# Recurrent mixer: pools, output gates and memory keys in another order

**Trace summary.** How to read it: one execution, slowest core, us unless ns; L and a number is a source line. 1 busy time by engine, 2 the same in 40 slices (tenths; PEclk the granted TensorE clock), 3 DMA queues, 4 the chain that set the end, 5 groups by cost and what they waited for, 6 DMA issues and landing times.

```text
span 3251.3 us, 39618 instructions
## 1 busy us (share of the span) xinstructions
PE 3215.4 (99%) x14786; PEld 2634.3 (81%) x14786; DVE 1699.0 (52%) x2490; ACT 1161.2 (36%) x1840; POOL 0.2 (0%) x4
## 2 busy tenths in 40 slices
PE   9999999999999999999999999999999999999998
PEld 7777777788888888888887888888888888788887
DVE  6564455564544555346655554345443675465443
ACT  5663555542222222233533322232222344332221
POOL 0000000000000000000000000000000000000000
PEclk9999999999999999999999999999999999999999
DMA  4333323232222222232321222322223223132222
GB/s 145 101 94 98 97 99 104 74 121 97 97 97 97 97 97 97 97 107 78 117 85 63 93 97 97 97 97 97 97 97 112 86 91 111 46 104 96 95 96 89
DMA packets 90696, 313.32 MB, mean 96 GB/s; under 512 B 10192, under 2 KB 12624, under 8 KB 90192
## 3 DMA queue, kind: packets, MB, share of 16 engines
q1 hardware_dynamic: 83376, 294.69, 27.3%
q10 hardware_dynamic: 7200, 16.97, 1.7%
HBM read 309.52 MB, written 2.10 MB: 96 GB/s over the span
## 4 chain that ended last, share of the span: by engine, by line
PE 95%; DVE 2%; ACT 1%; issue 1%; DMA 0%; SPq 0%; DVEq 0%; ACTq 0%
PE ps L1086 29%; PE ps L1088 29%; PE ps L1087 29%; PE ps L1273 1%; PE ps L1357 1%; PE ps L1262 1%; PE ps L1162 1%; PE ps L1251 1%; PE ps L1305 0%; PE ps L1288 0%; PE ps L1370 0%; PE ps L1254 0%; PE ps L1309 0%; PE ps L1394 0%; DMA raw<-in_weights 0%
## 5 line engine op out<-in xcount | busy, mean ns | idle before, releaser
L1086 PE MATMUL ps<-x_hi,whi 128*128 128x512 f32 x2400 | 945.0, 394 | 0.0
L1088 PE MATMUL ps<-x_hi,wlo 128*128 128x512 f32 x2400 | 934.7, 389 | 0.0
L1087 PE MATMUL ps<-x_lo,whi 128*128 128x512 f32 x2400 | 934.0, 389 | 0.0
L1411 ACT ACTIVATE whi<-raw 128x1024 fp32r<-128x1024 f32 (+1 forms) x555 | 583.1, 1053 | 903.5 <-DMA raw<-in_weights 901.0
L1695 DVE TENSOR_TENSOR wlo<-raw,whi 128x1024 fp32r<-128x1024 f32 x553 | 675.4, 1223 | 427.7 <-ACT whi L1411 418.8
L1086 PEld LDWEIGHTS ps<-x_hi,whi 128*128 128x128 f32 x2400 | 450.6, 188 | 97.6 <-issue 3.9
L1087 PEld LDWEIGHTS ps<-x_lo,whi 128*128 128x128 f32 x2400 | 450.7, 188 | 94.2 <-issue 2.4
L1088 PEld LDWEIGHTS ps<-x_hi,wlo 128*128 128x128 f32 x2400 | 450.4, 188 | 94.5
L1086 PE MATMUL ps<-h_hi,whi 128*128 128x512 f32 (+1 forms) x902 | 346.4, 384 | 0.0
L1088 PE MATMUL ps<-h_hi,wlo 128*128 128x512 f32 (+1 forms) x902 | 346.2, 384 | 0.0
L1087 PE MATMUL ps<-h_lo,whi 128*128 128x512 f32 (+1 forms) x902 | 346.2, 384 | 0.0
(11 more groups left out here) (288 smaller groups left out, 3311.1 us busy)
## 6 DMA issues: line engine op xcount, KB each, us to landing
raw<-in_weights SPq DMA_DIRECT2D x553, 512.0 KB, 3.2
bias<-in_biasB ACTq DMA_DIRECT2D x16, 384.0 KB, 3.2
bias<-in_biasA ACTq DMA_DIRECT2D x16, 256.0 KB, 3.0
mem_raw<-in_mem ACTq DMA_DIRECT2D x3, 1024.0 KB, 7.3
x_res<-in_x SPq DMA_DIRECT2D x8, 256.0 KB, 7.0
x_res<-in_x ACTq DMA_DIRECT2D x8, 256.0 KB, 3.2
out_x<-x_res SPq DMA_DIRECT2D x16, 128.0 KB, 1.8
raw<-in_weights SPq DMA_DIRECT2D x2, 256.0 KB, 4.0
```

Of the source, the lines that this page charges most:

```text
L1086: pe.matmul(out, hi, xhi, start=start, stop=False)
L1087: pe.matmul(out, hi, xlo, start=False, stop=False)
L1088: return pe.matmul(out, lo, xhi, start=False, stop=stop)
L1411: return act.activation(out, in_, ACT.Copy, scale=scale)
```

**Old kernel.**

- time, median of 3 runs: 3252.3 us (3251.94 to 3252.33)
- profiled execution: its time, its span: 3253.08 us, 3251.3 us
- TensorE matmuls busy: 3215.4 us (99%), 14786 instructions
- VectorE busy: 1699.0 us (52%)
- ScalarE busy: 1161.2 us (36%)
- mean granted TensorE clock: 0.997 of full
- share of TensorE in the chain that ended last: 95%

**Task.**

```python
def second_block(x, mem, ...):
    for l in range(2):
        x = x + 0.5 * swiglu(rmsnorm(x, ffn1_norm[l]), ffn1_w1[l], ffn1_w3[l], ffn1_w2[l])
        h = rmsnorm(x, mix_norm[l])
        proj = h @ w_in[l]
        q_a, f_a, i_a, g_a, u_b = jnp.split(proj, splits, axis=-1)      # 4 x 512 columns for 4 heads, 512 for 4 pools
        o_a = hgrn2_mixer(q_a, f_a, i_a, g_a, lb_all[l], hgrn_norm[l])  # gated recurrence over the tokens
        o_b = multiscale_pool(u_b, pool_w[l], pool_scale[l])            # trailing means over 2, 4, 8, 16 frames
        x = x + jnp.concatenate([o_a, o_b], axis=-1) @ w_out[l]
        x = x + mem_cross_attention(rmsnorm(x, xa_norm[l]), rmsnorm(mem, mem_norm[l]), xa_wq[l], xa_wkv[l], xa_wo[l])
        x = x + 0.5 * swiglu(rmsnorm(x, ffn2_norm[l]), ffn2_w1[l], ffn2_w3[l], ffn2_w2[l])
    return rmsnorm(x, final_norm)
```

**Change tried.** In each of the two layers, the columns and pools of pools 3 and 2 move from between the levels of the first head pair (levels 6 to 9) to the layer's first columns, among the value columns of the first pair. The output-gate columns of the first pair (the last two of `first_pair`) move from ahead of level 0 to behind levels 0 and 1, and the `silu` over them with them. The columns of the second pair that stood behind levels 0 to 3, 5, 7 and 9 now stand behind levels 2 to 7 (its gate columns: one beside the heads, one behind level 0 of the second pair), and pool 1 goes behind levels 8 and 9. Memory keys 6 and 7 move from behind levels 0 and 1 of the second pair to behind level 9 of the first. The value parts and the other keys move up accordingly. Pools use two PSUM banks in turn. No matmul, transfer or vector operation is added or removed; only the order changes.

```diff
--- before.py
+++ after.py
@@ -640,18 +640,29 @@
         memload()
 
         first_pair = pair_jobs(0)
-        for k, go in enumerate(first_pair):
+        opening = first_pair[:4] + [lambda: pool_job(3), first_pair[4], lambda: pool_job(2), first_pair[5]]
+        for k, go in enumerate(opening):
             go()
             if k == 3:
                 hprep(0, s.njobs - 1)
+            elif k == 5:
+                pool_rest(3)
             memparts[k]()
         memsum()
-        step("hsilu", l=l, pr=0, need=("evac", s.njobs - 1))
         second_pair = pair_jobs(1)
-        levels(0, [[second_pair[0]], [second_pair[1]], [second_pair[2]], [second_pair[3]],
-                   [lambda: pool_job(1)], [second_pair[4], lambda: pool_rest(1)], [lambda: pool_job(2)],
-                   [second_pair[5], lambda: pool_rest(2)], [lambda: pool_job(3)],
-                   [second_pair[6], lambda: pool_rest(3)]])
+        jk = {}
+        needm = {k: [("ml", (1 + l, k))] for k in range(DC)}
+
+        def key_job(c):
+            nonlocal needm
+            jk[c] = column("xa_wkv_2", l, c, rhs="mem2", n=NM, evac="scalem", dst=("XK", c), need=needm)
+            needm = {}
+
+        def hsilu(pr):
+            step("hsilu", l=l, pr=pr, need=("evac", s.njobs - 1 - pr))
+        levels(0, [[first_pair[6], lambda: pool_rest(2)], [first_pair[7], lambda: hsilu(0)],
+                   [second_pair[0]], [second_pair[1]], [second_pair[2]], [second_pair[3]], [second_pair[4]],
+                   [second_pair[5]], [lambda: pool_job(1)], [lambda: key_job(6), lambda: key_job(7), lambda: pool_rest(1)]])
 
         def between(first):
             evacuated = s.njobs - 2
@@ -662,17 +673,10 @@
             step("poolsum", l=l, g=0)
             hprep(1, evacuated)
         first, second = heads_out(0, between)
-        second_pair[7]()
+        second_pair[6]()
         second[0]()
         pool_rest(0)
         second[1]()
-        jk = {}
-        needm = {k: [("ml", (1 + l, k))] for k in range(DC)}
-
-        def key_job(c):
-            nonlocal needm
-            jk[c] = column("xa_wkv_2", l, c, rhs="mem2", n=NM, evac="scalem", dst=("XK", c), need=needm)
-            needm = {}
 
         x_group = {}
 
@@ -686,20 +690,19 @@
         def keys(*cs):
             return [lambda c=c: key_job(c) for c in cs]
 
-        kv = keys(6, 7) + value_parts(4) + keys(0, 1) + value_parts(0) + keys(2, 3, 4, 5)
-        levels(1, [kv[0:1], [kv[1], second[2]], kv[2:3], kv[3:4],
-                   kv[4:6] + [lambda: step("hsilu", l=l, pr=1, need=("gnorm", (("H", l, 1), 0)))],
-                   kv[6:7], kv[7:8], kv[8:9], kv[9:11], kv[11:12]])
+        kv = value_parts(4) + keys(0, 1) + value_parts(0) + keys(2, 3, 4, 5)
+        levels(1, [second_pair[7:], [kv[0], second[2]], kv[1:2], kv[2:3], kv[3:4], [kv[4], lambda: hsilu(1)],
+                   kv[5:6], kv[6:7], kv[7:9], kv[9:10]])
         def between(first):
-            kv[12]()
+            kv[10]()
             first[0]()
         first, second = heads_out(1, between)
-        kv[13]()
+        kv[11]()
         first[1]()
         second[0]()
-        kv[14]()
+        kv[12]()
         second[1]()
-        kv[15]()
+        kv[13]()
         first[2]()
         norm += 1
         mix_rows = (4, 5, 6, 7, 0, 1, 2, 3)
@@ -1016,8 +1019,7 @@
             return (("S0", "S1"), S) if li % 2 == 0 else (("T0", "T1"), TR)
 
         def pool_bank(g):
-
-            return (("T1", PS[:, 3, :]), ("O", O), ("O", O), ("S0", PS[:, 0, :]))[g]
+            return ("S0", PS[:, 0, :]) if g % 2 else ("T1", PS[:, 3, :])
 
         def turn_slot(a):
```

**Outcome.** New time over old: 1.0021, so close to no change.

The kernel after the change takes 3259.86 us (median of 10 runs, 3258.13 to 3262.18) against 3252.32 us before (10 runs, 3251.03 to 3254.14): a ratio of 1.0021, 95% interval 1.0013 to 1.0029. It is slower by 7.5 us. The profiled execution took 3258.13 us with a span of 3256.3 us, 5.0 us more than the span of before; it is the fastest of the ten.

What follows compares the result with a forecast made beforehand. The prediction took TensorE to bound both recurrent mixers: 12.1 us to win, less 4.6 us of waits in the second pairs and 4.2 us in the openings, saves 3.3 us, perhaps 1 us more: 3248.3 us, between 3243 and 3254.

Steps and rivals of the forecast that it cites:

- Where the time could be won: Second head pairs of both layers: waits and lowered clock of 12.1 us in all, the most the change can win there.
- 4.6 us of waits that stay: Second head pair, before level 3: about 6 us of VectorE work against some 4 us of TensorE work, 2.3 us per layer.
- The sums of pool 3: Opening of each layer: sums end near 1458.0, TensorE wants them at 1455.9; about 2.1 us new wait each, 4.2 us.
- The first step that failed: Opening of each layer: the only new wait counted was for pool 3's sums, about 2.1 us each, 4.2 us in all.
- The second step that failed: Opening of each layer: the forecast sum put 4.2 us of new waits there and no clock drop behind them.
- The slower case of the prediction: Openings: stalls bring 3.6 us clock drop per layer, second pairs win nothing back; 4.2 + 7.2 us added, about 3264 us; slower 0.10.
- some hidden idle time: Opening: VectorE's idle time there might hide part of the new waits, perhaps 1 us more saved.

**Why the prediction was wrong.**

The main cause of the measured outcome: the change makes TensorE wait twice in the opening of each of the two layers (the eight columns ahead of level 0 of the first head pair, and the first one behind it), 2.11 us ahead of a pool's matmul and 1.23 us ahead of a transpose, 6.7 us in all, and the clock falls behind these waits. That costs more than the second head pairs win. The prediction expected 3248.3 us, between 3243 and 3254 us. With the first half of the change alone (pools and output gates) the kernel took 3265.63 us, 12.8 us over the 3252.81 us of before. With the second half alone (keys, gates of the second pair) it took 3247.11 us, 5.7 us under it. With the whole change and two moves of order in the opening, which take away those two waits, it took 3246.93 us, against 3259.86 us of the change as made.

Point by point:

- **Where the time could be won: right in kind, 1.8 us too large.** The prediction read 6.9 us of waits and 5.2 us of lowered clock in the second pairs of the two layers as the most to win, and forecast 4.6 us of waits that stay, 2.3 us ahead of level 3 in each layer. 5.3 us stay (1.41, 0.63 and 0.79 us in layer 0, 2.25 and 0.23 us in layer 1), and the granted clock there rose from 0.91 and 0.96 over 40 us to 1.00. It placed the layer 0 wait ahead of level 3 alone. It has three pieces: for the PSUM bank of the gate column, ahead of level 3, and for the bank of a value part. In layer 1 the forecast place and size are right (2.25 us); that layer 0 comes to a like sum is luck. Against a forecast of 12.1 - 4.6 = 7.5 us, the second half alone measured 5.7 us, and 6.4 us between the profiled executions. Waits and clock were added as if they were apart: about 0.9 us of the lowered clock passed while TensorE was idle anyway, and TensorE's busy time fell by 4.6 and not 5.2 us.
- **The sums of pool 3: right.** The prediction added up VectorE's list behind the preparation and found that the pool's matmul would wait 2.1 us in each layer, from 1455.9 to 1458.0 in layer 0. It waited 2.11 us in both, in layer 0 from 1455.51 to 1457.62; both ends came 0.4 us early. Putting that matmul one column later, with the value columns already next to each other, took the kernel from 3254.26 to 3246.93 us.
- **The first step that failed: the opening was taken to have only that wait.** The prediction followed VectorE's list and not the PSUM banks. The change makes the second value column the last of the eight columns ahead of level 0, and its transpose (each value column is transposed by TensorE into a PSUM bank) is put one column behind it. There it stands behind the sums of the memory's norm, which go into the same bank, and has to wait until VectorE, after a reciprocal of 1.75 us, has read them: 1.23 us in each layer. Before, two gate columns stood between, and the transposes were made before the sums. With the second value column put ahead of pool 2's column, the kernel went from 3259.86 to 3254.26 us. "PSUM — Partial Sum Buffer" of the Trainium skill, in its section "Engine vs sequencer instructions", says that matmuls start and complete in program order. The trace agrees: the pool's matmul at 1480.65 and level 1 at 1481.82 follow the transpose of 1480.18 and not one of them passes it.
- **The second step that failed: no clock was counted behind the new waits.** The sum of the prediction counted the clock in what was to be won and put none behind the new waits. Each of the two moves gave back more than its wait: 5.6 us for 2 x 1.23 = 2.5 us (6.1 us if each kernel is taken against its own runs of before, which differ by 0.5 us), and 7.3 us for 2 x 2.11 = 4.2 us. That is about 3.1 us beyond the waits in each case, and a drop of the clock costs 1.7 us in the rows of the profile. The slower case of the prediction (3264 us) had these drops at 3.6 us in each layer, but only together with second pairs that win nothing back, and gave it one chance in ten.
- **Sum.** Forecast was 12.1 - 4.6 - 4.2 = 3.3 us saved, with some hidden idle time 4.0 us. With the terms that were missing, 2.5 us for the transposes and 3.1 + 3.1 us of clock, it becomes 3.3 - 8.7 = -5.4 us. Measured were -7.5 us; the second half's gain, 5.7 instead of 7.5 us, is the rest within 0.3 us. The clock terms and this gain are differences between the same measured kernels, so that the sum closes says that the parts add up, and is no further proof of the cause.

In the profiled execution of the change the clock reads nearly as in that of before (5.1 us each, of which about 0.9 us of before fell into a wait), and the waits (12.0 against 6.9 us) make up the difference of the spans, 5.0 us. That pair understates the change: the profiled execution of before took 3253.08 us, 0.8 us over its median, and that of after is 1.7 us under its own. The other runs of after lie near 3258.4, 3260.1 and 3262.2 us, in steps of about the 1.7 us of one drop. That they differ by further drops is an inference.

**What to carry to other kernels.**

When independent work is moved to fill gaps, look at the place that it goes to with two lists: what the engine that prepares it has already to do there, and who else uses its PSUM bank in the new order. A small operation of TensorE that waits for one bank holds up everything behind it, and putting it on the other side of one column cost nothing here. And a wait on a busy TensorE is to be priced with the clock drop that may follow it: here the waits of 2.11 us cost on average 1.7 times their length, and those of 1.23 us 2.3 to 2.5 times. The two are not always to be added, as the engine that prepares the work may set the pace: before the change, a drop ahead of level 3 of the second pair in layer 1 only stood in for a longer wait (1.23 us with it, 2.79 us without it).

**What the runs showed of the hardware.**

TensorE's clock can fall to half behind a short wait, and it doesn't always do so behind the same one. In the kernel after the change, the pool's matmul waits 2.11 us in both layers. In layer 0 the granted clock then stays at 1.00 (in three pieces of 4 us from 1456 on, the first two of them below); in layer 1 it is 0.69 and 0.88 in the two pieces from 2548:

```profile
1456.00:1460.00 4.00, 2.38 (x9) 1.64 (x10) 3.90 (x9) 1.19 (x2) 0.00 (x0) 1.00 0.40 131
1460.00:1464.00 4.00, 4.00 (x19) 3.31 (x18) 2.90 (x5) 1.79 (x4) 0.00 (x0) 1.00 0.02 4
```

TensorE's timeline in layer 1, after the change, shows it at the single matmul: the starts of neighbours are 0.43 us apart, at half the clock (1.2 of 2.4 GHz), and with full clock they are 0.23 us apart.

```profile
2550.43 0.63 PE L1089 MATMUL ps<-x_lo,whi 128*128 128x512 f32 x1
2550.86 0.63 PE L1090 MATMUL ps<-x_hi,wlo 128*128 128x512 f32 x1
```
```profile
1459.51 0.39 PE L1089 MATMUL ps<-x_lo,whi 128*128 128x512 f32 x1
1459.74 0.40 PE L1090 MATMUL ps<-x_hi,wlo 128*128 128x512 f32 x1
```

"TensorE: Matmul & The Clock Gate" of the Trainium skill, in its Part 1 on the clock gate, names the same two states and says that where the change from the low to the high state falls varies from run to run of one kernel. The traces agree on the two states. They hold one execution of each kernel, and show that the fall varies between kernels and layers: behind the same wait of 2.11 us, the clock fell in layer 0 and not in layer 1 with the first half of the change alone, in layer 1 and not in layer 0 with the whole change, and in both with the second value column put ahead.

The clock also goes with the spread of one kernel's times. The five runs of the first half alone took 3262.38 to 3268.32 us, and their mean granted clock went from 0.997 in the fastest to 0.995 in the slowest. Of the eleven with the second value column put ahead, the one of 3258.45 us has 0.996 and the others (3252.35 to 3255.05 us) 0.998. Which waits the drops follow is known only for the profiled executions, and there the opening is not the only place: three of the six profiles (the first half alone and the two with moved columns) have a drop near 8 us, behind a wait of 2.1 to 2.7 us at the start of the kernel; in the other three that wait is 1.0 to 1.1 us and the clock stays up. Each of those three executions is also the slowest of its kernel.
